# Modulation vectors of the second block: columns folded in feed-forward rounds, rows of own tokens by column-tiled matmuls

### What is the reference?

```python
x = first_block(...)     # attention, memory attention, then h + (silu(gate) * up) @ w_down
mod = jnp.einsum('bd,dm->bm', jax.nn.silu(c), w_ada[l]) + b_ada[l]      # 6 * 1024
shift1, scale1, gate1, shift2, scale2, gate2 = jnp.split(mod[:, None, :], N_MOD, axis=-1)
h = rms_norm(x, g_norm1[l]) * (1 + scale1) + shift1
proj = jnp.einsum('bsd,dn->bsn', h, w_in[l])
...                      # stick-breaking attention and mLSTM
x = x + gate1 * jnp.einsum('bsm,md->bsd', mixed, w_out[l])
h2 = rms_norm(x, g_norm2[l]) * (1 + scale2) + shift2
x = x + gate2 * peer(h2, w_q_peer[l], sub_keys[l], expert_u[l], expert_v[l])
```

### What does the change do?

Sixteen columns (shift1, scale1) are folded in four feed-forward rounds (5 to 8), four at a time, into the first columns of the bank that the round's hidden products then overwrite, and copied out by VectorE. The bias is no longer added afterwards: GpSimd sets `ada` to the bias on the diagonals before the first slab is added, so the first slab of each third is added and not only written. The other 32 columns aren't folded. Two groups of four matmuls with a 128 x 32 block of ones make shift2, scale2, gate1 and gate2 as rows for the own tokens, one quarter of the width per group of 32 partitions, in banks 2 and 3; ScalarE copies them out. `g_norm2` is spread in the same layout by 8 small matmuls, in place of the 16 for the two gates. The second modulation is applied to rows ahead of the transposes, in place of columns after them. The raw rows lie where `sub_keys` is loaded later, so the queue now waits for `mod_rows_finished` ahead of that load. The low part of one slab is made in two halves.

```diff
 ADA_IN_CHUNK = (3, 2, 2, 2, 2, 2, 2, 2, 3, 3, 0)
+
+FOLD_AT = range(5, 9)
+FOLDED = 2 * KT // len(FOLD_AT)
...
-h_own, g1, g2, gated = (h[:, 0, n * QUARTER:n * QUARTER + QUARTER] for n in range(4))
-gate_both = h[:, 0, QUARTER:3 * QUARTER]
+h_own, gated = h[:, 0, 0:QUARTER], h[:, 0, 3 * QUARTER:D]
+
+mod_first = h[:, 0, QUARTER:3 * QUARTER].rearrange("p (m n) -> p m n", m=2)
+mod_last = h[:, 1, 0:2 * QUARTER].rearrange("p (m n) -> p m n", m=2)
+mod_last_raw = carve(OWN_COLS * KT + QUARTER, 2, QUARTER)
+mod_copied = (mod_first, mod_last_raw)
+gate1, shift2, scale2, gate2 = mod_first[:, 0], mod_first[:, 1], mod_last[:, 0], mod_last[:, 1]
+norm2_rows = carve(OWN_COLS * KT, QUARTER)
+of_rows = lambda n: ada[:, n, :].rearrange("p (m j n) -> p m j n", m=2, j=QUARTERS)
...
-    SP.wait_ge(*after("ada_columns_made", 2))
+    SP.wait_ge(*after("mod_rows_made", 2))
     load_own(0)
     load_own(1)
...
         load_tail(n)
         if n == TAIL_OUT - 1:
+            SP.wait_ge(*after("mod_rows_finished", 1))
             SP.dma_start(sk.rearrange("p m n -> p (m n)"), a["sub_keys"]).then_inc(sem("sub_keys_loaded"), 16)
...
+        if k == ADA_OPENS:
+
+            POOL.wait_ge(*after("mem_mixed", TB))
+            for n in range(ADA_N):
+                b_ada = cols[:, C_ADA + 2 * KT * n:C_ADA + 2 * KT * n + 2 * KT]
+                shape = [P, 2 * KT, P]
+                POOL.tensor_tensor(ada[:, n, :].rearrange("p (k m) -> p k m", m=P), ident[:].unsqueeze(1).to_broadcast(shape),
+                                   b_ada.unsqueeze(2).to_broadcast(shape), ALU.mult).then_inc(sem("ada_opened"), 1)
         POOL.wait_ge(*after("variance_made", k + 1))
         POOL.tensor_tensor(stat[rows, at0:at0 + n], stat[rows, at0:at0 + n], minus_half[rows, 0:n],
                            ALU.pow).then_inc(sem("rstd_made"), 1)
...
+        if c in FOLD_AT and 0 in halves:
+            PE.wait_ge(*after("ada_added", FOLD_AT.index(c) + 1))
...
+    def fold_columns(c, js):
+
+        PE.wait_ge(*after("ada_summed", KT))
+        for j in js:
+            at = (FOLDED * FOLD_AT.index(c) + j) * P
+            ins = mm(ps[:, hidden_bank(c), j:j + 1], ada[:, 0, at:at + P], ones[:, 0:1])
+        if js[-1] == FOLDED - 1:
+            ins.then_inc(sem("ada_columns_made"), 1)
+
+    def rows_of_own(n):
+
+        for j in range(QUARTERS):
+            ins = mm(ps[of_quarter(j), 1 + n, :].rearrange("p (m n) -> p m n", m=2), ones[:, 0:OWN], of_rows(n)[:, :, j])
+        ins.then_inc(sem("mod_rows_made"), 1)
...
-        add_products(c - 2)
+        if c in FOLD_AT:
+            fold_columns(c, range(0, FOLDED // 2))
+            add_piece(c - 2, 0, 0)
+            fold_columns(c, range(FOLDED // 2, FOLDED))
+            add_piece(c - 2, 0, 1)
+            add_products(c - 2, (1,))
+        else:
+            add_products(c - 2)
...
     PE.wait_ge(*after("ff_hidden_lo", FF_N))
     add_products(FF_N - 1, (0,)).then_inc(sem("first_rows_made"), 1)
 
-    def fold_ada(blocks):
-
-        for j in blocks:
-            ins = mm(ps[:, 7, j:j + 1], ada[:, j // 16, (j % 16) * P:(j % 16) * P + P], ones[:, 0:1])
-        ins.then_inc(sem("ada_columns_made"), 1)
-
-    PE.wait_ge(*after("ada_summed", ADA_SLABS))
-    fold_ada(range(0, 16))
     add_piece(FF_N - 2, 1, 1)
     add_products(FF_N - 1, (1,))
     x_transposes(MIX2, 4, 0)
-    fold_ada(range(16, 48))
-
-    def second_rows():
-        PE.wait_ge(*after("ada_added", 2))
-        x_transposes(MIX2, 4, 1)
+    PE.wait_ge(*after("residual_added", TB * FF_STAGE + 2))
+    PE.wait_ge(*after("ada_summed", ADA_SLABS))
+    rows_of_own(1)
 
 
     take(S_KSB)
     part_products(0, S_KSB, MIX2, 0, 0)
     take(S_KSB + 1)
-    part_products(0, S_KSB + 1, MIX2, 1, 0, second_rows)
+    part_products(0, S_KSB + 1, MIX2, 1, 0, lambda: x_transposes(MIX2, 4, 1))
+    rows_of_own(2)
     for half in range(2):
         part_products(0, S_KSB + half, MIX2, half, 1)
...
+    PE.wait_ge(*after("mod_rows_copied", 2))
...
-    for n2, m in enumerate((2, 5)):
-        for k in range(KT):
-            o = 2 * P * n2 + (k % 2) * P
-            ins = mm(ps[of_quarter(k // 2), 7, o:o + P], cols[:, C_ADA + 8 * m + k:C_ADA + 8 * m + k + 1].to_broadcast([P, OWN]),
-                     ident[:])
-    ins.then_inc(sem("gate_rows_made"), 1)
+    for k in range(KT):
+        at = (k % 2) * P
+        ins = mm(ps[of_quarter(k // 2), 7, at:at + P], cols[:, C_N2 + k:C_N2 + k + 1].to_broadcast([P, OWN]), ident[:])
+    ins.then_inc(sem("norm2_rows_made"), 1)
...
+    for n in range(2):
+        ACTE.wait_ge(*after("mod_rows_made", n + 1))
+        ACTE.activation(mod_copied[n], ps[:, 2 + n, :].rearrange("p (m n) -> p m n", m=2), ACT.Copy).then_inc(
+            sem("mod_rows_copied"), 1)
     ACTE.wait_ge(*after("block2_constants_loaded", 64))
...
-    ACTE.wait_ge(*after("gate_rows_made", 1))
-    ACTE.activation(gate_both, ps[:, 7, :], ACT.Copy).then_inc(sem("gate_rows_copied"), 1)
+    ACTE.wait_ge(*after("norm2_rows_made", 1))
+    ACTE.activation(norm2_rows, ps[:, 7, 0:QUARTER], ACT.Copy).then_inc(sem("mod_rows_copied"), 1)
...
+            DVE.wait_ge(*after("ada_opened", n + 1))
             if n == 0:
                 DVE.wait_ge(*after("condition_made", 1))
-            ins = DVE.tensor_scalar(ada[:, n, :], ada_raw(m), cols[:, C_SC:C_SC + 1], None, ALU.mult)
         else:
             DVE.wait_ge(*after("ada_summed", m))
-            ins = DVE.scalar_tensor_tensor(ada[:, n, :], ada_raw(m), cols[:, C_SC + k:C_SC + k + 1], ada[:, n, :],
-                                           ALU.mult, ALU.add)
-        ins.then_inc(sem("ada_summed"), 1)
+        DVE.scalar_tensor_tensor(ada[:, n, :], ada_raw(m), cols[:, C_SC + k:C_SC + k + 1], ada[:, n, :],
+                                 ALU.mult, ALU.add).then_inc(sem("ada_summed"), 1)
...
+    def add_columns(c):
+
+        n = FOLD_AT.index(c)
+        columns = cols[:, C_ADA + FOLDED * n:C_ADA + FOLDED * n + FOLDED]
+        DVE.wait_ge(*after("ada_columns_made", n + 1))
+        DVE.tensor_copy(columns, ps[:, hidden_bank(c), 0:FOLDED]).then_inc(sem("ada_added"), 1)
+        if c == FOLD_AT[-1]:
+            DVE.wait_ge(*after("ada_added", len(FOLD_AT)))
+            V(DVE.scalar_tensor_tensor(cols[:, C_G1:C_G1 + 8], cols[:, C_ADA + 8:C_ADA + 16], 1.0, cols[:, C_N1:C_N1 + 8],
+                                       ALU.add, ALU.mult))
...
+            if c + 1 in FOLD_AT:
+                add_columns(c + 1)
...
+    def slab_lo_half(n, half):
+        slot, part = n % NSLOT, slice(half * SLAB // 2, half * SLAB // 2 + SLAB // 2)
+        DVE.wait_ge(hi_made[slot], n // NSLOT + 1)
+        ins = DVE.tensor_tensor(slab_lo[:, slot, part], raw[:, slot, part], slab_hi[:, slot, part].bitcast(f32), ALU.subtract)
+        if half:
+            ins.then_inc(lo_made[slot], 1)
+
+    slab_lo_half(S_KSB + 1, 0)
     V.after()
     shifted_norm(2, S_KSB - 1, MIX2, 4, cols[:, C_G1:C_G1 + 8], cols[:, C_ADA:C_ADA + 8],
-                 between=first_modulation, later=lambda: add_ada(1))
...
+    DVE.wait_ge(*after("mod_rows_copied", 3))
+    DVE.wait_ge(*after("own_residual_loaded", 16 * QUARTERS))
+    V(DVE.tensor_copy(gate2, mod_last_raw[:, 1]))
+    DVE.scalar_tensor_tensor(scale2, mod_last_raw[:, 0], 1.0, norm2_rows, ALU.add, ALU.mult).then_inc(
+        sem("mod_rows_finished"), 1)
...
-    DVE.wait_ge(*after("gate_rows_copied", 1))
...
-    V(DVE.tensor_tensor(gated, ps[:, 6, 0:QUARTER], g1, ALU.mult))
+    V(DVE.tensor_tensor(gated, ps[:, 6, 0:QUARTER], gate1, ALU.mult))
     V.after()
     DVE.wait_ge(*after("own_residual_loaded", 16 * QUARTERS))
     DVE.tensor_tensor(h_own, h_own, gated, ALU.add).then_inc(sem("own_residual_made"), 1)
+    DVE.wait_ge(*after("own_residual_made", 1))
+    V(DVE.tensor_tensor(gated, h_own, scale2, ALU.mult))
     DVE.wait_ge(*after("own_squares_summed", 1))
     own_var = stat[:, STAT_PEER:STAT_PEER + 1]
     DVE.tensor_scalar(own_var, ps[:, 2, 0:1], 1.0 / D, EPS, ALU.mult, ALU.add).then_inc(sem("variance_made"), 1)
+    V.after()
     DVE.wait_ge(*after("rstd_made", next(rstds)))
-    DVE.tensor_scalar(xs_own, h_own, own_var, None, ALU.mult).then_inc(sem("own_normed"), 1)
+    DVE.scalar_tensor_tensor(xs_own, gated, own_var, shift2, ALU.mult, ALU.add).then_inc(sem("own_normed"), 1)
     DVE.wait_ge(*after("own_transposed", 1))
-    by_feature = lambda x: x.rearrange("p (q b) -> p q b", q=QUARTERS)
-    of_feature = lambda c: by_feature(cols[:, c:c + KT]).unsqueeze(3).to_broadcast([P, QUARTERS, KT // QUARTERS, OWN])
-    x_by_feature = x_gained.rearrange("p (q b) t -> p q b t", q=QUARTERS)
-    V(DVE.tensor_tensor(x_by_feature, ps[:, 0, 0:QUARTER].rearrange("p (b q t) -> p q b t", q=QUARTERS, t=OWN),
-                        of_feature(C_G2), ALU.mult))
-    V.after()
-    DVE.tensor_tensor(x_by_feature, x_by_feature, of_feature(C_ADA + 24), ALU.add).then_inc(sem("own_x_made"), 1)
+    DVE.tensor_copy(x_gained.rearrange("p (q b) t -> p q b t", q=QUARTERS),
```

(15 more changed lines are left out.)

### Where does the old version spend its time?

How to read it: one execution, slowest core, us unless ns; L and a number is a source line. 1 busy time by engine, 2 the same in 40 slices (tenths; PEclk the granted TensorE clock), 3 DMA queues, 4 the chain that set the end, 5 groups by cost and what they waited for, 6 DMA issues and landing times.

```text
span 578.5 us, 8104 instructions; the slowest of 8 cores (565.2 to 578.5 us)
## 1 busy us (share of the span) xinstructions
PE 497.4 (86%) x3367; PEld 403.6 (70%) x3367; DVE 382.2 (66%) x593; ACT 212.5 (37%) x286; POOL 53.4 (9%) x56
## 2 busy tenths in 40 slices
PE   7999999999999999999999999999999950533334
PEld 4688787888889999999999998968987630100000
DVE  1773785876677888888876885374952185844444
ACT  1763647554728344433434434053430100100000
POOL 0001200202000000000000000020000043433200
PEclk9999999999999999999999999688888875555555
DMA  7994260453099999999999968377479429999996
GB/s 209 337 342 169 93 253 38 151 213 146 23 305 359 314 344 343 342 344 345 325 322 295 321 227 271 101 273 224 151 239 320 168 87 311 336 344 344 346 344 223
DMA packets 22708, 148.12 MB, mean 256 GB/s; under 512 B 3208, under 2 KB 4488, under 8 KB 5520
## 3 DMA queue, kind: packets, MB, share of 16 engines
q1 hardware_dynamic: 17632, 113.00, 57.4%
q0 software_dynamic: 4752, 33.56, 17.1%
q10 hardware_dynamic: 288, 1.05, 0.8%
HBM read 147.34 MB, written 0.13 MB: 255 GB/s over the span
## 4 chain that ended last, share of the span: by engine, by line
PE 70%; DMA 17%; DVE 7%; POOL 2%; issue 2%; ACT 2%; SPq 0%; DVEq 0%; POOLq 0%
PE psum L542 67%; DMA late_slabs<-in_experts,arena 15%; PE psum L545 3%; DVE slab_lo L1554 2%; DMA slab_raw<-in_w_in 2%; ACT arena L1381 1%; POOL statistics L515 1%; POOL slab_raw L523 1%; POOL late_slabs L523 1%; DVE arena L1853 0%; DVE statistics L1635 0%; DVE arena L1641 0%; ACT slab_hi L1236 0%; DVE arena L2242 0%; DVE arena L1809 0%
## 5 line engine op out<-in xcount | busy, mean ns | idle before, releaser
L1554 DVE TENSOR_TENSOR slab_lo<-slab_raw,slab_hi 128x2048 fp32r<-128x2048 f32 x60 | 136.5, 2288 | 25.4 <-ACT slab_hi L1236 25.2
L542 PE MATMUL psum<-slab_hi,x_parts 128*128 128x512 f32 x400 | 134.1, 408 | 1.2 <-DVE slab_lo L1554 1.2
L1236 ACT ACTIVATE slab_hi<-slab_raw 128x2048 fp32r<-128x2048 f32 x60 | 114.0, 1909 | 53.3 <-PE psum L542 42.1
L542 PE MATMUL psum<-x_parts,slab_hi 128*128 128x256 f32 x704 | 128.9, 285 | 0.0
L542 PEld LDWEIGHTS psum<-x_parts,slab_hi 128*128 128x128 f32 x704 | 111.8, 194 | 0.8
L542 PE MATMUL psum<-x_parts,slab_lo 128*128 128x256 f32 x352 | 100.3, 285 | 0.0
L542 PEld LDWEIGHTS psum<-slab_hi,x_parts 128*128 128x128 f32 x400 | 78.3, 196 | 18.6 <-issue 2.5
L542 PE MATMUL psum<-slab_lo,x_parts 128*128 128x512 f32 x200 | 80.5, 402 | 0.0
L542 PEld LDWEIGHTS psum<-x_parts,slab_lo 128*128 128x128 f32 x352 | 68.4, 194 | 0.0
L542 PE MATMUL psum<-slab_raw,arena 128*32 128x256 f32 (+1 forms) x176 | 26.5, 568 | 42.0 <-DVE arena L2231 39.6
L515 POOL TENSOR_TENSOR statistics<-statistics,minus_half 128x2 f32<-128x2 f32 (+4 forms) x15 | 21.0, 1403 | 432.4 <-DVE statistics L1577 193.7
(11 more groups left out here) (285 smaller groups left out, 551.8 us busy)
## 6 DMA issues: line engine op xcount, KB each, us to landing
arena<-in_w_ada SPq DMA_DIRECT2D x24, 1024.0 KB, 8.7
slab_raw<-in_w_gu SPq DMA_DIRECT2D x22, 1024.0 KB, 9.6
slab_raw<-in_w_in SPq DMA_DIRECT2D x15, 1024.0 KB, 11.3
slab_raw<-in_w_down SPq DMA_DIRECT2D x11, 1024.0 KB, 11.0
slab_raw<-in_w_out SPq DMA_DIRECT2D x8, 1024.0 KB, 6.5
late_slabs<-in_w_q_peer SPq DMA_DIRECT2D x8, 1024.0 KB, 13.3
arena<-in_w_own SPq DMA_DIRECT2D x4, 1536.0 KB, 12.9
slab_raw<-in_w_mem_kv SPq DMA_DIRECT2D x4, 1024.0 KB, 9.4
```

Of the source, the lines that this page charges most:

```text
L542: return PE.matmul(out, lhsT, rhs, start=start, stop=stop)
L1236: ACTE.activation(slab_hi[:, slot, :], raw[:, slot, :], ACT.Copy).then_inc(hi_made[slot], 1)
L1554: DVE.tensor_tensor(slab_lo[:, slot, :], raw[:, slot, :], slab_hi[:, slot, :].bitcast(f32), ALU.subtract).then_inc(lo_made[slot], 1)
```

### How long did it take before?

| | before |
|---|---|
| time, median of 3 runs | 573.23 us (572.87 to 574.11) |
| profiled execution | span 578.5 us, the slowest of 8 cores (565.2 to 578.5 us) |
| TensorE busy | 497.4 us (86%) |
| VectorE busy | 382.2 us (66%) |
| ScalarE busy | 212.5 us (37%) |
| GpSimd busy | 53.4 us (9%) |
| chain that ended last | PE 70%, DMA 17%, DVE 7% |
| `w_q_peer` transfers | 8 of 1024 KB, median 13.3 us from issue to landing |

### Did it help?

The edit cost 1.5% of the run time.

The changed kernel takes 582.39 us (median of 4, 581.29 to 607.70 us) against 573.67 us for the kernel before: ratio 1.0154, 95% interval 1.0134 to 1.0174. It is 1.5% slower. In some runs some cores of one die (cores 0 to 3 or 4 to 7) are granted a lower clock, as in the one of 607.70 us, which the ratio leaves out, and as in nearly all runs of the experiments (cores 4 to 7, in the kernel before as well), so the times of the experiments are held against the kernel before on the same chip and their stretches are read from cores 0 to 3.

A forecast was written before the change was run, and what follows sets the result against it. TensorE was taken to set the pace up to the query projections, then the late transfers of key table and query slabs; -11 + 8 + 0.5 = -2.5 us gave 570.7 us, range 566.5 to 576.

The forecast's parts named there:

- the fold: TensorE, before the second rows' transposes: the 32 columns' 10.7 us go, eight wide column-tiled matmuls of some 1.5 us replace them.
- all 3.6 us of the sixteen columns: First 16 columns, moved into four feed-forward rounds where TensorE is just as busy: their 3.6 us stay.
- the wait for the second rows' norm: TensorE, with no fold to hide behind, waits for this norm; matmuls losing their half clock roughly pay for it.
- Gain up to the query projections: about 10 to 11.5 us: Start to query projections: fold replaced, gate rows 0.6 us less, one VectorE tail pass 0.4 us less; 10 to 11.5 us gained.
- have over 15 us before anything needs them, and I charge nothing: The three GpSimd passes that open the sums: over 15 us of slack, so no cost charged.
- the late query slabs: Nine 1 MB transfers issued from about 438.5, last landing about 467: projections end 6 to 7 us later, 7 to 9 at full clock.
- -11 + 8 + 0.5: Sum of gain up to the query projections, late key table and query slabs, and waiting TensorE's lower clock: -2.5 us.

### Why was the prediction wrong?

It said 570.7 us, 2.5 us faster; measured were 582.39 us, 8.7 us slower, ratio 1.0154 (1.0134 to 1.0174). Stretches are told for core 6, the slowest of the profile after, and for the same core before.

**Main cause.** The key table now overlays modulation rows that are still in use, so the one queue that issues transfers in order stops until VectorE has finished them, and the eight slabs of query weights behind it stop too, though none of them lies over these rows. On core 6 the nine transfers were issued at 428.4 us, only 16.8 us ahead of the query matmuls that need them; TensorE waited 10.9 us for them, and the time from the first query matmul to the first choice of experts went from 9.2 to 21.7 us. With only this late issue put into the kernel before, it lost 10.2 us on one chip (ratio 1.017), and the stretch took 17.9 to 20.3 us. With the change kept and only the order turned round, the slabs ahead of the table, the stretch was 6.4 to 7.2 us and the kernel ran at 0.985 and 0.988 of the kernel before on two chips; the change as it stands is at 1.015 on a third and was not run on those two.

**Right: the fold.** The prediction took the fold of 32 columns off the path, 10.7 us on the core it read and 9.5 us on core 6. From GpSimd's root for the feed-forward rows to the first own-column matmul core 6 gained 11.5 us, of which 9.8 us lie behind the start of the second block's transposes. The two groups of row matmuls took 2.1 us together, where 1.5 us was assumed. The other 1.7 us were gained in the rounds, where the prediction kept all 3.6 us of the sixteen columns; and the wait for the second rows' norm, which was to use up the returned clock, did not come. The feed-forward rounds with the sixteen columns show TensorE busy in nine tenths or more of every slice, as before. TensorE ran at a granted clock of 0.73 during the fold (360 to 369 us) and of 0.55 behind it (369 to 375 us); from 345 to 390 us it now runs at 1.00 (the 2.4 GHz level).

**Wrong: "Gain up to the query projections: about 10 to 11.5 us".** Core 6 reached them 2.9 us earlier (445.19 against 448.08 us). Two terms were missing. First, the own weights overlay the sums and are issued only after the last row matmuls, at 369.0 us, no earlier than before, so TensorE's 11.5 us lead ran into their landing and that of the value slabs behind them: TensorE waited 2.3 us for the last own weights and 3.2 us for the normed keys, and 6.8 us were given back by the mLSTM weights. With the second group of row matmuls put ahead of the key products, that stretch took 47.8 to 47.9 us where it had been 50.2 to 53.9 on the same chip with the group in its old place. Second, the bias in the sums: GpSimd's three passes and the first slab that must be added to it.

**Wrong: GpSimd's passes "have over 15 us before anything needs them, and I charge nothing".** Nothing waited for their result, but they took 14.86 us beside VectorE, whose low parts of a slab grew from 2.29 to 3.38 and 4.57 us; the root for the feed-forward rows came 3.5 us later. By the rows about 1 us of that is the first slab, added in 2.34 us and no longer written in 1.28 us (an estimate). Without the passes and the add (the bias left out) the low parts were 2.29 us again, and the stretch some 2 us shorter on the chip of that run. Only operations with both inputs in SBUF grew, while those with one input in PSUM kept 1.21 and 1.27 us. The Trainium skill, page "SBUF — State Buffer", section "Who interferes with whom", states that a VectorE instruction with two SBUF inputs contends with a GpSimd instruction that reads SBUF; by that rule these operations and no others should suffer, and the trace agrees. The two engines took turns by whole operations: a low part begun at 154.98 us, during the first pass, ended 2.2 us after that pass did (156.2 us), and the second and third pass, with a low part inside each, took 5.66 us where the first took 3.62 us.

**Right mechanism, too small: the late query slabs.** The prediction named this wait and charged 7 to 9 us on cores at full clock. On core 6 it cost 12.6 us, on the eight cores 11 to 15.5 us. By the prediction's figures the last slab lands 29.9 us after VectorE begins the multiply that makes the mLSTM weights (467 less 437.1); TensorE's last wait ended 34.2 us after it (461.52 less 427.36). The issue came 1.0 us after the multiply's start, no bytes moved before 430 us, the rate was 282 to 354 GB/s and not 352 throughout, and the stream ended near 459 us, so it took about 29 us and not 27. Another 2 us lie between the last bytes and the matmuls. And the clock fell to 0.50 while TensorE waited, and from the last wait to the first choice 5.4 us passed; the whole stretch without waits took 6.4 us where the slabs stood ahead of the table.

Taken together the forecast was -11 + 8 + 0.5. Measured on core 6: -11.5 for the fold, +6.8 for the own weights, +3.5 for the passes and the longer add, +12.6 for the query slabs and -2.5 for the rest (-1.44 and -0.87 in the first and last stretch, where cores of one kernel differ by more, and -0.17), which is +8.8 before rounding. The late slabs turn the change into a loss, but of the 11.3 us between forecast and measurement they account for 4.1 us; the own weights, put at nothing, account for 6.8 us and the passes with the add for 3.5 us, less 0.5 us more from the fold and the 2.5 us of the rest. The largest error is the wait for the own weights.

### What carries over to other kernels?

Before a buffer is laid over one that is still in use, look at what stands behind its load in the same in-order queue: the new wait holds up every later transfer, and here 9.4 MB with its own load, at about 325 GB/s, came 10 us late and cost 12.6 us, where the work taken off had gained 11.5 us. Put loads that need no wait first. When work is taken off the path, move the issue of the next transfers forward by the same time, or the lead ends as a wait for data; and a pass on an idle engine isn't free just because nobody waits for its result: here GpSimd's passes and VectorE's low parts held each other up.

### What did the runs show that was not expected?

One late transfer group shows up twice: 10.9 us of waits on core 6, and then a granted clock of 0.50 (the 1.2 GHz level) for TensorE from 455 to 465 us. With the slabs ahead of the key table all of cores 0 to 3 took 6.4 to 7.2 us from the first query matmul to the first choice of experts. The eight cores of the kernel before took 6.4 to 9.2 us: there the table stands ahead of the slabs as well, and TensorE of core 6, with 9.2 us, already waited 0.48 and 1.81 us for them.
